# Moving VectorE work out of the third front, and the order of ScalarE's work at the seams of an MLP

**Trace summary.** One profiled execution on the slowest core, in us unless ns is written; L12 is line 12 of the kernel. 1 busy time (PEld: TensorE's weight loads), 2 busy tenths in 40 slices (PEclk: granted clock), 3 DMA queues, 4 the chain that ended last, 5 costly groups with the idle time before them and its releaser, 6 DMA issues.

```text
span 3277.5 us, 62725 instructions; the slowest of 8 cores (3264.2 to 3277.5 us)
## 1 busy us (share of the span) xinstructions
PE 3171.4 (97%) x22468; PEld 2058.8 (63%) x22468; DVE 2033.1 (62%) x3045; ACT 1144.7 (35%) x2458; POOL 847.9 (26%) x882
## 2 busy tenths in 40 slices
PE   6999999999999999999899999999899999999998
PEld 4655666666666656666566666665566666666667
DVE  4464335978776645533597877664962259787765
ACT  2233223534434233322353443422331135344342
POOL 0220000353454021000035445302400003534540
PEclk7999999999999999999999999999999999999999
DMA  7666786566667986677967667798557666666783
GB/s 151 103 136 125 161 170 121 107 126 121 124 127 137 184 178 148 135 161 161 160 118 127 122 124 128 140 204 188 118 114 148 114 123 107 126 122 124 126 144 98
DMA packets 83696, 446.92 MB, mean 136 GB/s; under 512 B 11168, under 2 KB 19552, under 8 KB 39648
## 3 DMA queue, kind: packets, MB, share of 16 engines
q0 software_dynamic: 48672, 349.58, 60.7%
q1 hardware_dynamic: 29136, 87.87, 8.8%
q10 hardware_dynamic: 5584, 5.45, 0.5%
HBM read 769.82 MB, written 28.24 MB: 243 GB/s over the span
## 4 chain that ended last, share of the span: by engine, by line
PE 86%; DVE 7%; DMA 3%; issue 2%; ACT 1%; POOL 0%; DVEq 0%; SPq 0%; ACTq 0%; POOLq 0%
PE ps L163 86%; DMA wsl<-wst 1%; DVE wE L163 1%; DVE wD L163 1%; DVE wS L163 1%; DMA ush<-ud 1%; DVE ctEX L163 1%; DVE a2p L163 1%; DVE ct L163 1%; DVE ctS L163 1%; DMA vec<-vecs 0%; DVE a2e L163 0%; DVE rden L163 0%; DMA ud<-um 0%; POOL ct L163 0%
## 5 line engine op out<-in xcount | busy, mean ns | idle before, releaser
L163 PE MATMUL ps<-nT,wsl 128*128 128x352 bf16 (+3 forms) x5632 | 875.5, 315 | 19.2 <-DVE nT L163 11.5
L163 PEld LDWEIGHTS ps<-nT,wsl 128*128 128x128 bf16 x5632 | 550.3, 99 | 338.5 <-issue 53.8
L163 POOL DMA_DIRECT2D wsl<-wst x326 | 182.4, 560 | 1439.7 <-PE ps L163 1226.1
L163 ACT ACTIVATE ps<-ps 128x352 f32<-128x352 f32 x504 | 226.1, 449 | 555.1 <-PE ps L163 350.1
L163 PE MATMUL ps<-a2p,wsl 128*128 128x352 bf16 (+2 forms) x2464 | 374.4, 305 | 0.0
L163 PEld LDWEIGHTS ps<-a2p,wsl 128*128 128x128 bf16 x2464 | 235.9, 98 | 113.8 <-issue 0.8
L163 DVE TENSOR_TENSOR wS<-wsl 128x2048 bf16<-128x2048 bf16 x168 | 263.7, 1569 | 15.5 <-DMA wsl<-wst 15.5
L163 PE MATMUL ps<-hbe,wD 128*128 128x352 bf16 x1536 | 260.5, 312 | 4.1 <-ACT ps L163 4.1
L163 PE MATMUL ps<-hbp,wsl 128*128 128x352 bf16 x1536 | 260.6, 313 | 2.3 <-DVE hbp L163 1.3
L163 PE MATMUL ps<-hbp,wS 128*128 128x352 bf16 x1536 | 260.5, 313 | 0.0
L163 PE MATMUL ps<-mixT,wsl 128*128 128x352 bf16 x1536 | 231.3, 314 | 7.0 <-DMA wsl<-wst 6.2
(11 more groups left out here) (190 smaller groups left out, 4418.1 us busy)
## 6 DMA issues: line engine op xcount, KB each, us to landing
wsl<-wst POOLq DMA_DIRECT2D x326, 1024.0 KB, 9.6
H<-x SPq DMA_DIRECT2D x48, 352.0 KB, 8.7
xrP<-x SPq DMA_DIRECT2D x32, 352.0 KB, 5.2
xrX<-x SPq DMA_DIRECT2D x32, 352.0 KB, 21.7
y<-H SPq DMA_DIRECT2D x8, 1408.0 KB, 15.2
xs<-xp SPq DMA_DIRECT2D x8, 512.0 KB, 7.8
wx<-wst POOLq DMA_DIRECT2D x3, 1024.0 KB, 22.4
ud<-um ACTq DMA_DIRECT2D x64, 46.0 KB, 4.2
```

The lines of the kernel that those rows point to most:

```text
L163: i = getattr(eng, ins[0])(**ins[1])
```

**Starting point.**

| what | value |
|---|---|
| time, median of 3 runs | 3276.46 us (3275.22 to 3503.25) |
| the profiled execution's own time | 3279.14 us |
| its span, slowest of 8 cores (3264.2 to 3277.5) | 3277.5 us |
| PE busy / DVE busy / ACT busy / POOL busy | 3171.4 / 2033.1 / 1144.7 / 847.9 us |
| third front: DVE reciprocal of 128x512 `rden`, x10 | 3353 ns each |
| the same: add to `rden` and multiply into `qoT`, 128x512, x10 each | 684 and 692 ns |
| the same: product `wpr` and sum `wac`, x16 each | 1226 and 1186 ns |
| the same: `cw` 128x1024, x8 | 1378 ns |
| the same: cast to `cT`, x6 | 654 ns |
| the same: `TENSOR_SCALAR` on `rden`, 64x64, x16 | 283 ns |
| all waits of PE from 2185 to 2400 us | 18.2 us |

**Computes.**

```python
n = rmsnorm(x); q, k, v, ua, ub, gl = split(n @ w_in)      # 2048 -> 1024+256+256+1024+1024+4096
ya = sliding_window_attention_with_sinks(q, k, v)          # 16 heads of 64, window 128
c  = silu(layernorm(depthwise_conv31(ua * sigmoid(ub)) + conv_b)) @ w_conv_o
h  = x + (sigmoid(gl0) * (ya @ w_attn_o) + sigmoid(gl1) * c) @ w_out
y  = rmsnorm(h + relu(rmsnorm(h) @ w_up)**2 @ w_down)      # D_FF = 8192
```

**Patch.** It has three parts. In the third front the tap matrices `cw` of m = 0, 1, 2 are computed between the query slabs, the casts of the convolution's result to bf16 are given to ScalarE, and four small additions of a sample unit become one. The last three entries of the attention list (the last two units and the flush) and the last four pieces of the sample convolution leave the third front: they are emitted in the 16 steps of the gates that follow, between the two last convolutions and ahead of the layer norm's statistics (16 tasks in all; before, 14). In `mlp`, at the edge quad M7's mask and ReLU are done by VectorE in one instruction, where GpSimd multiplied and ScalarE applied the ReLU before; and at the turn the seed copies of M4 are emitted ahead of M7's square on ScalarE.

```diff
--- before.py
+++ after.py
@@ -816,6 +816,11 @@
                     values(*prev[0])
                 prev[0] = None
 
+            def taps(m):
+                P.op("dve", "tensor_tensor", out=cw_[m % 3][:, :, :, :].rearrange("p b t c -> p (b t) c"),
+                     in0=ctb[:, 32 * m:32 * m + 32].unsqueeze(2).broadcast_to([128, 32, 32]),
+                     in1=ctb[:, 256:288].unsqueeze(1).broadcast_to([128, 32, 32]), op=ALU.mult)
+
             def sample_q(a):
                 P.op("act", "copy", out=qS[:, a, :].rearrange("p (b g t) -> p g b t", b=16, g=4),
                      in_=qo[:, a * 4:a * 4 + 4, Mp:Mp + 64].rearrange("p g (b t) -> p g b t", t=4))
@@ -848,9 +853,8 @@
                 P.op("pe", "matmul", out=bD[:, 0:256], lhsT=onesb[:, :], rhs=pc[:, 0:256], start=False, stop=True)
                 r = rden[a]
                 v4 = lambda x: x[hs, 0:256].rearrange("p (b g t) -> p g b t", b=16, g=4)
-                for gq in range(4):
-                    P.op("dve", "tensor_scalar", out=v4(r)[:, gq], in0=v4(bD)[:, gq],
-                         scalar1=esk[hs, kv * 4 + gq:kv * 4 + gq + 1], scalar2=None, op0=ALU.add)
+                v3 = lambda x: x[hs, 0:256].rearrange("p (b g t) -> p b g t", b=16, g=4)
+                tt(v3(r), v3(bD), esk2[hs, a, :].unsqueeze(1).unsqueeze(3).broadcast_to([64, 16, 4, 4]), ALU.add)
                 P.op("dve", "reciprocal", out=r[hs, 0:256], in_=r[hs, 0:256])
                 tt(qo[hs, a * 4:a * 4 + 4, Mp:Mp + 64].rearrange("p g (b t) -> p g b t", t=4), v4(bO), v4(r), ALU.mult)
 
@@ -866,6 +870,8 @@
                     w = slab()
                 if j == 4:
                     side.extend((sample_units(0) if last else []) + units(0))
+                if last and j in (1, 2, 3):
+                    taps(j - 1)
                 if last and j == 2:
                     P.dma("pool", stb[:, :, :, :], stT[:, :].rearrange("p (k b r) -> p k b r", k=8, b=16), "d_st")
                 for c0, n in CH:
@@ -874,15 +880,15 @@
                     step()
             if last:
                 side[:0] = sample_units(1)
-            side.extend(units(1) + [flush])
+            tail = units(1) + [flush]
+            side.extend(tail[:3] if last else tail)
 
 
             def glu(m):
                 u = um_[m % 2]
                 wl = slab(after=[ud[m - 1]] if m else ())
-                P.op("dve", "tensor_tensor", out=cw_[m % 3][:, :, :, :].rearrange("p b t c -> p (b t) c"),
-                     in0=ctb[:, 32 * m:32 * m + 32].unsqueeze(2).broadcast_to([128, 32, 32]),
-                     in1=ctb[:, 256:288].unsqueeze(1).broadcast_to([128, 32, 32]), op=ALU.mult)
+                if not last or m > 2:
+                    taps(m)
                 if not first:
                     P.op("act", "copy", out=u[:, 0:32], in_=cuT[:, m, :])
                 if last:
@@ -934,7 +940,10 @@
                 add_square(S2, A[:, 0:Mp], m == 0, 0, Mp, sq[:, 0:Mp])
                 if m > 0:
                     tt(S1[:, 0:Mp], S1[:, 0:Mp], A[:, 0:Mp], ALU.add)
-                P.op("dve", "tensor_copy", out=cT[:, m, 0:Mp], in_=A[:, 0:Mp])
+                if last:
+                    act(cT[:, m, 0:Mp], A[:, 0:Mp], AF.Copy)
+                else:
+                    P.op("dve", "tensor_copy", out=cT[:, m, 0:Mp], in_=A[:, 0:Mp])
 
             def sample_products(m, h):
 
@@ -974,18 +983,25 @@
                 glu(m)
                 if m >= 2:
                     conv(m - 2)
-            for f in late:
-                f()
             drain()
             if not last:
                 P.op("act", "copy", out=kH[:, :, :], in_=kT[:, :, Mp:Mp + 128])
-            side.extend([lambda: conv(6), lambda: None, lambda: None, lambda: conv(7), lambda: None, lambda: ln_stats(g)])
+            n = lambda: None
+            if last:
+                def samples_out():
+                    P.op("dve", "tensor_copy", out=S1[:, Mp:M], in_=wss[:, 0, :])
+                    P.op("dve", "tensor_copy", out=S2[:, Mp:M], in_=wss[:, 1, :])
+                    P.op("dve", "tensor_scalar", out=ucs[:, :, :], in0=ucs[:, :, :], scalar1=0.5, scalar2=None,
+                         op0=ALU.mult)
+                    P.dma("sp", uo[:, :, :], ucs[:, :, :], "d_uo")
+
+                seq = lambda *fs: lambda: [f() for f in fs]
+                assert len(late) == 4
+                side.extend([lambda: conv(6), seq(tail[3], late[0]), late[1], lambda: conv(7), seq(tail[4], late[2]),
+                             seq(late[3], samples_out), flush, lambda: ln_stats(g)])
+            else:
+                side.extend([lambda: conv(6), n, n, lambda: conv(7), n, lambda: ln_stats(g)])
             side.extend([lambda m=m: ln_apply(g, m, acc[m % 2]) for m in range(8)])
-            if last:
-                P.op("dve", "tensor_copy", out=S1[:, Mp:M], in_=wss[:, 0, :])
-                P.op("dve", "tensor_copy", out=S2[:, Mp:M], in_=wss[:, 1, :])
-                P.op("dve", "tensor_scalar", out=ucs[:, :, :], in0=ucs[:, :, :], scalar1=0.5, scalar2=None, op0=ALU.mult)
-                P.dma("sp", uo[:, :, :], ucs[:, :, :], "d_uo")
 
         def gates(g):
 
@@ -1251,7 +1267,7 @@
                     take(q, "M5", turn)
                     c5 = res["M5"]
                     product(q, "M7")
-                    take(q, "M7")
+                    take(q, "M7", edge)
                     if turn:
                         weights(g, q + 1, "E")
                         early(q + 1, "M3")
@@ -1276,10 +1292,11 @@
                     P.dma("sp", cso[:, :, :], st[:, 4:30, :], "d_o3")
                 product(q, "M2")
                 take(q, "M2")
-                if up:
-                    square(q, "M7", res["M7"], True)
                 if turn:
                     early(q + 1, "M4")
+                if up:
+                    square(q, "M7", res["M7"], not edge)
+                if turn:
                     weights(g, q + 1, "D")
                 product(q, "M6")
                 take(q, "M6", edge)
```

**After the run.** Run time stayed within half a per cent, down by 0.49%.

The changed kernel takes 0.9951 of the time before, 95% interval 0.9935 to 0.9967. With 3276.67 us before that is 16 us less, or about 3260.6 us (the times that count lie between 3259.29 and 3262.12 us). Core 1's span is 3256.7 us, where it was 3277.5.

What follows compares the result with a forecast made beforehand. TensorE was taken to bound the kernel, so only its waits could be won: 3276.5 less 9 us (third front, net) and 14.5 us (seams) gives 3253 us, 8 times in 10 between 3243 and 3266.

Steps and rivals of the forecast that it cites:

- the seams: At the MLP's nine turns, about 1.6 of some 2.1 us of waits each would go: 14.5 us.
- the front: End of the third front: about 12 of 18.2 us of TensorE's waits go, 3 us charged in the gates, net 9 us.
- a round figure of 1.6 instead of 2.1 us a seam: At each of nine turns, about 1.6 us of some 2.1 us of waits would go.
- The waits: In the third front, about 12 of TensorE's 18.2 us of waits would go as work leaves VectorE.
- The largest single wait counted on: At the third front's last step, TensorE waits 5.9 us for the first gate's tile, with VectorE the bound there.
- the charge: In the gates' steps, about 20 us more on VectorE fill it nearly to the brim: 3 us charged.
- The feared overflow: VectorE overflows in the gates, some 25 us of waits, and seam waits only shift: about 3285 us; no separate chance given.

Runs made afterwards that it cites:

- the repeated run: The whole change measured again, beside the next kernel and the kernel before on one chip: ratio 0.9935 to the kernel before, interval 0.9921 to 0.9949, 21 us less.

**Why the prediction was right, and which of its terms was not.**

The prediction was 3253 us, 23.5 us less than before, with a range of 3243 to 3266. The measured 3260.6 us lies in the range, and the gain was 16 us in one measurement and 21 in another. By the lengths of the stages it is 18.7 us: the seams came as forecast, and the front gave about half of its term.

**The main cause: ScalarE's copies at the seams of the MLP.** A seam is the place where the up products of a block of hidden features end and its down products begin; there are nine. The kernel's blocked products share PSUM banks through short copies by ScalarE. TensorE waited 21.9 us in all for these copies, 17.8 us of it at the nine seams. At each of them 1.43 to 1.80 us stood before the first down product that needs the copy: the copy stood on ScalarE behind a ReLU that waited for GpSimd. With the copy emitted ahead of that ReLU, and with the mask and ReLU of the product at the edge of the block done by VectorE, all waits for the copies fell to 2.9 us, and the three MLPs became 13.9 us shorter. Those two edits alone, with the front as before, took 16.4 us off (ratio 0.9950, 0.9937 to 0.9963). The prediction said 14.5 us: 1.6 us at each of nine seams. That term held.

The order of the copies is the larger part: alone it gave 11.8 us (0.9964, 0.9948 to 0.9979), took away the wait before the first down product at all nine seams and left a longest wait of 0.7 us for such a copy. The Trainium skill, page "TensorE: Matmul & The Clock Gate", section "Architectural detail: the array is 16× 32×32, not 1× 128×128", says that ScalarE and VectorE take their queues strictly first in, first out. The traces agree: before, at one seam, the ReLU waited 1.32 us for GpSimd and the copy behind it started at 926.11 us, though the products that it copies had ended by 924.0; after, the copy ran 1.4 us before that ReLU. ScalarE before, core 1, behind the ReLU of 925.12 (the square, then the copy):

```profile
925.70 0.50 ACT L163 ACTIVATE a2p<-ct 128x352 bf16<-128x352 f32 x1
...
926.11 0.45 ACT L163 ACTIVATE ps<-ps 128x352 f32<-128x352 f32 x1
```

**What was paid back at the seams.** The waits for VectorE's sums of the squared features, which the down products read, rose from 0.8 to 4.4 us, and those for the features themselves to 0.8 us. So 19.0 us of removed waits gave 14.6 net. The prediction had allowed for this only as a round figure of 1.6 instead of 2.1 us a seam; it did not name the new wait. It comes mainly because TensorE arrives earlier. At the first seam, counted from the start of the last up product, TensorE reached the products that read these sums after 8.8 us where it had taken 10.5, while VectorE began the first of the sums only 0.5 us earlier. The wait was there with the order of the copies alone (3.3 us).

**The third front: right in sign, about twice too large in the net.** The prediction let 12 of 18.2 us of waits go in the front, charged 3 us in the gates, and had 9 us net. By the stages' mean lengths the front with its 16 gate steps became 9.1 us shorter, the rest of the gates 4.3 us longer: 4.8 us net. With the front's part alone, the same two figures were 8.7 and 4.0 us, and the kernel took 7.5 us less (interval 4 to 11 us), so 9 us is not excluded by that time, but the stages say 5. Two steps of the estimate were mis-sized:

- *The waits.* Up to the first branch the mean idle time of TensorE went from 18.2 to 12.8 us, 5.4 and not 12. The largest single wait counted on, 5.9 us put down to the first gate's tile, was taken for the front's last step. It stands in the gates' fourth step, before the eighth convolution, whose input comes back from DRAM (`ush<-ud`). All eight cores wait before that instruction, 2.5 to 6.2 us and 4.2 on the mean, and six of the eight waits are put down to that transfer. That the transfer held the other two cores as well is likely and not shown. A lighter VectorE took little of it: in the changed kernel the two last convolutions waited 2.8 to 3.7 us per core, 3.2 on the mean (3.7 in the repeated run). The waits for the gated unit's result did fall, from 7.2 to 2.8 us. Moving the seventh convolution two steps later gained nothing either (0.9954, 0.9940 to 0.9968), because TensorE then waited 0.5 to 2.9 us for the eighth one's transfer and 0.8 to 2.2 us for ScalarE.


  The eighth convolution of the kernel before, on core 0 and then on core 1:

```profile
2387.06 4.00 PE L163 MATMUL ps<-ush,cw 128*32 128x320 bf16 x64 [3.71 <-DMA ush<-ud]
```

```profile
2396.49 4.46 PE L163 MATMUL ps<-ush,cw 128*32 128x320 bf16 x64 [5.89 <-ACT tAH L163]
```

- *The clock.* The prediction counted waits alone. In the front, idle time and a lower granted clock go together: on the mean of the cores, length times the missing share of the clock was 7.8 us before and 3.6 us after (5.4 in the repeated run; the share is printed to 0.01, so single cores are coarse). That is the rest of the 9 us.

**The gates: the charge was near in size, and its reason was not the one given.** The prediction said that 20 us more on VectorE would fill the gates' steps nearly to the brim, and charged 3 us; 4.3 us were paid. But VectorE's load in those steps rose only from 41.1 to 43.5 us of some 54 (core 1), since part of the work was already done there before. What came late is the layer norm. The last two of its eight results came 1.22 and 1.55 us late for the first branch (2.8 us), and the clock fell once behind them. Before, the last result was begun 0.7 us ahead of the first branch; after, 5.4 us behind that branch's start. Of these 6 us, 4.7 come from the order of the task list: the statistics' product stands two tasks later (16 tasks in all, before 14) and starts 21.5 us ahead of the branch instead of 26.2. The rest, 1.2 us, lies between that product and VectorE's first reciprocal behind it. So it is partly luck that the charge came out near. The rows are core 1 of the changed kernel: the two waits, then the 20 us that begin with them, where the clock is the third number from the end.

```profile
2415.99 0.31 PE L163 MATMUL ps<-cT,wsl 128*128 128x352 bf16 x1 [1.22 <-ACT cT L163]
2417.84 2.39 PE L163 MATMUL ps<-cT,wsl 128*128 128x352 bf16 x9 [1.55 <-ACT cT L163]
```

```profile
2416.00:2436.00 20.00, 18.45 (x112) 11.48 (x113) 12.42 (x24) 1.26 (x2) 0.64 (x2) 0.91 0.53 106
```

Without the moved attention and sample work, but with the convolution's tap matrices computed earlier, its casts done by ScalarE and four small additions merged, the gates behind the first branch had no wait and took 190.9 us as before, the front with its gate steps was 3.3 us shorter, and the kernel's time did not move clearly (0.9993, 0.9983 to 1.0003). So the move earns the larger part of the front's 9 us and pays 4 of them back.

**The feared overflow** of some 25 us in the gates did not come: 2.8 us of waits is all that stood there, with 4.3 us of length.

**What to carry to other kernels.**

When an engine waits for a short copy of another, look at what stands ahead of that copy in its queue: here an instruction of no urgency that waited for a third engine, repeated nine times, was worth more than some 15 us of work taken out of a stretch in which VectorE was the busiest engine. When work is moved from a full stretch to one with spare time, price the last consumer of that second stretch, not its mean load: here two more tasks ahead of the layer norm made its last results 6 us later against their consumer, while the load hardly rose. And read a wait that carries a term on all cores, and look at the instruction that waits, before it goes into the sum: one core's wait for a tile stood at the same instruction as another core's wait for a transfer.

**What the runs showed of the hardware that was not expected.**

TensorE's granted clock fell from its 2.4 GHz level to 1.2 GHz though no wait near it was long. On core 1 of the changed kernel TensorE waited 1.22 us, ran one product, waited 1.55 us and ran on; the clock was 1.00 up to the second wait, 0.50 from 2419 to 2421 us and 1.00 again from 2422. Over the 20 us from 2416 its mean is 0.91, which costs about 1.8 us on top of 2.8 us of waiting. The kernel before had no idle time in this stretch and a clock of 1.00. The Trainium skill, page "TensorE: Matmul & The Clock Gate", section "HAM oscillation — how this bites in real kernels", tells of a kernel whose waits for transfers drop the clock again and again, so that every wait is followed by slow products. This trace agrees in that the clock fell behind waits; here they were shorter, they were waits for ScalarE, and the clock fell once.
